# A fused decoder layer on eight cores: the loads of x, the spread of a bias, the place of two statistics and the stores of the outputs are rearranged

### What does this kernel compute?

```python
h = rmsnorm(x, g_mix); z = h @ w_in + b_in             # 1024 -> 7168
glu = a_lin * sigmoid(a_gate)                          # stage A
ya = causal_depthwise_conv31(concat(conv_prev, glu)) + conv_b
ya = silu(layernorm(ya)) @ w_a_out                     # stage AO
u, v = split(gelu(zb)); v = layernorm(v)               # stages V and U
mixed = einsum('gts,bnsgc->bntgc', tril(w_s), v) + b_s # 8 groups, 128 x 128
yb = (u * mixed) @ w_b_out                             # stage B
m = sigmoid(g_a) * ya + sigmoid(g_b) * yb              # stage GATES
x = x + m @ w_o                                        # stage O
x = x + square(relu(rmsnorm(x) @ w_ff1)) @ w_ff2       # F1, F2
x = x + sigmoid(rmsnorm(x) @ w_ple_gate + b) * (p @ w_ple)   # G, PE
y = rmsnorm(x, g_final)
# outputs: y, the last 30 glu rows (window), the normalised v
```

### Which lines change?

The second half of x is loaded by SyncE's queue behind the first half, ahead of the weights, and not by ScalarE's. The chunk mixer's bias b_s was read by a DMA that wrote it to all 128 partitions in stage V; now 4 KB go to one partition at the start, two matmuls with a row of constants inside the warm-up spread it over the partitions into PSUM, and four copies of ScalarE put it into gb, to which the mixer's results are added in place. The taps and the state are loaded behind later chunks, VectorE makes its first low half before any tap and copies the state later, and fewer taps stand ahead of the root of v's variance. The variance of v is taken a tile later, the convolution's mean at tile 44 (it was at 49) and its variance at 51 (it was at 53), with the work of VectorE and ScalarE on them moved to match. The last glu rows are copied aside twice by GpSimd and stored by SyncE's queue after v. y is scaled and stored in four pieces, alternately from two queues.

```diff
-WARM_UP = 20
+WARM_UP, BS_AT = 20, 16
+TAPS_BEHIND, STATE_BEHIND = 3, 5
+Y_ROWS = 2
-AUX_AT = {"v_mean": 31, "v_var": 35, "turn0": 42, "turn1": 42, "turn2": 43,
-          "mix0": 44, "mix1": 45, "mix2": 47, "mix3": 48, "c_mean": 49, "c_var": 53,
+AUX_AT = {"v_mean": 31, "v_var": 36, "turn0": 42, "turn1": 42, "turn2": 43,
+          "c_mean": 44, "mix0": 44, "mix1": 45, "mix2": 47, "mix3": 48, "c_var": 51,
...
+        window_aside = relu.rearrange("p k t -> p (k t)")[:, 0:window_cols].rearrange("p (s k t) -> p s k t", s=2, k=KD)
+        window_kept = gated[:, KB - KD:, :].rearrange("p k t -> p (k t)")[:, 0:window_cols].rearrange("p (s k t) -> p s k t", s=2, k=KD)
+        bs_row = prod[0:1, 0, :, :].rearrange("p g t -> p (g t)")
+        bs_rows = acc[:, EARLY_BANKS:BANKS, :].rearrange("p b (g t) -> p (b g) t", t=CHUNK)
...
@@ SyncE
             load_x(sp, 0)
+            load_x(sp, 1)
...
-                if c == PIECEWISE:
+                if c == TAPS_BEHIND:
                     sp.dma_start(taps[:, :, :], io["taps"]).then_inc(taps_loaded, 16)
+                if c == STATE_BEHIND:
                     sp.dma_start(state_rows, io["state"]).then_inc(hist_loaded, 16)
             sp.wait_ge(v_copied, 2)
             sp.dma_start(io["v"], v_kept[:, :, :]).then_inc(v_stored, 16)
-            half_k = KD // 2
-            sp.wait_ge(y_done, 1)
-            sp.dma_start(io["y"][:, 0:half_k, :], y[:, 0:half_k, :]).then_inc(y_stored, 16)
+            sp.wait_ge(window_moved, 2)
+            sp.dma_start(io["window"], window_kept).then_inc(glu_stored, 16)
+            for n in (0, 2):
+                rows = slice(n * Y_ROWS, (n + 1) * Y_ROWS)
+                sp.wait_ge(y_done, n + 1)
+                sp.dma_start(io["y"][:, rows, :], y[:, rows, :]).then_inc(y_stored, 16)
@@ TensorE
-            for _ in range(WARM_UP):
+            for n in range(WARM_UP):
+                if n == BS_AT:
+                    pe.wait_ge(bs_row_loaded, 16)
+                    for half in range(2):
+                        last = pe.matmul(acc[:, EARLY_BANKS + half, :], ones_d[0:1, :], bs_row[:, half * 512:(half + 1) * 512], start=True, stop=True)
+                    last.then_inc(bs_spread, 1)
                 pe.matmul(aux[:, 1, 0:P], ones_d[:, :], ones_b[:, :], start=True, stop=True)
@@ ScalarE
-            load_x(act, 1)
+            act.dma_start(bs_row, io["bs_p"]).then_inc(bs_row_loaded, 16)
...
                 act.activation(xg[:, k, :], x[:, k, :], ACT.Copy, scale=col(G_MIX, k)).then_inc(xg_done, 1)
+            act.wait_ge(bs_spread, 1)
+            for n in range(2):
+                act.activation(gb[:, 2 * n:KB:3, 0:CHUNK], bs_rows[:, n:GROUPS:2, :], ACT.Copy, scale=float(D)).then_inc(bs_placed, 1)
+            for n, rows in enumerate((slice(0, P // 2), slice(P // 2, P))):
+                act.activation(gb[rows, 1:KB:3, 0:CHUNK], bs_rows[rows, n:GROUPS:2, :], ACT.Copy, scale=float(D)).then_inc(bs_placed, 1)
             root("norm1")
...
-                    act.dma_start(bs_p[:, :, :].rearrange("p g t -> p (g t)"), io["bs_p"].partition_broadcast(P)).then_inc(bs_loaded, 16)
...
-                if i == KB - 1:
-                    act.wait_ge(window_copied, 2)
-                    act.dma_start(io["window"], window_rows).then_inc(glu_stored, 16)
...
-            act.wait_ge(y_done, 2)
-            act.dma_start(io["y"][:, KD // 2:, :], y[:, KD // 2:, :]).then_inc(y_stored, 16)
+            for n in (1, 3):
+                rows = slice(n * Y_ROWS, (n + 1) * Y_ROWS)
+                act.wait_ge(y_done, n + 1)
+                act.dma_start(io["y"][:, rows, :], y[:, rows, :]).then_inc(y_stored, 16)
@@ GpSimd
+            pool.wait_ge(window_copied, 2)
+            pool.wait_ge(tile_done, GATE_TILES[-1] + 1)
+            pool.tensor_copy(window_aside, window_rows).then_inc(window_moved, 1)
             pool.wait_ge(a_done, KD)
...
+            pool.wait_ge(m_done, KD)
+            pool.wait_ge(window_moved, 1)
+            pool.tensor_copy(window_kept, window_aside).then_inc(window_moved, 1)
@@ VectorE
-            dve.wait_ge(taps_loaded, 16)
-            dve.wait_ge(hist_loaded, 16)
-            dve.tensor_copy(glu[:, :, SAMP:SAMP + HIST], state_rows.rearrange("p (k t) -> p k t", k=KD)).then_inc(hist_placed, 1)
-            dve.wait_ge(hist_placed, 1)
...
-            dve.wait_ge(taps_loaded, 16)
-            taps_of((0, 1), 3)
             low_half(0, 0)
             low_half(0, 1)
-            taps_of((0, 1), 4)
+            dve.wait_ge(taps_loaded, 16)
+            dve.wait_ge(bs_placed, 4)
+            taps_of((0, 1), 2)
             for q in range(1, N_EARLY):
                 for part in range(2):
                     low_half(q, part)
                     early_sum(EARLY_TILES[2 * q - 2 + part])
+                if q == 1:
+                    dve.wait_ge(hist_loaded, 16)
+                    dve.tensor_copy(glu[:, :, SAMP:SAMP + HIST], state_rows.rearrange("p (k t) -> p k t", k=KD)).then_inc(hist_placed, 1)
...
-            taps_of((0, 1), TAPS - 13)
-            taps_of((3, 4, 5), 14)
+            taps_of((0, 1), TAPS - 8)
+            taps_of((3, 4, 5), 10)
             dve.wait_ge(v_done, KB)
             sum_tiles(vt, N, KB, vsq)
...
             sum_tiles(vsq, N, KB, vsq)
-            taps_of((3, 4, 5), 7)
+            taps_of((3, 4, 5), 3)
             inverse("v_var")
...
-            taps_of((3, 4, 5), TAPS - 26)
+            taps_of((3, 4, 5), TAPS - 18)
...
+            wait_aux(dve, "c_mean")
+            mean = aux_bank("c_mean")
+            dve.tensor_tensor(xa[:, :, :], conv[:, :, :], over_tiles(mean[:, 0:N], KD), ALU.subtract).then_inc(c_centred, 1)
             dve.wait_ge(u_done, KB)
             for q in range(4):
+                if q == 2:
+                    dve.wait_ge(c_squared, 1)
+                    sum_tiles(sq, N, KD, sq)
...
-                dve.tensor_tensor(gb[:, 3 * q:3 * q + 3:2, 0:CHUNK], parts[:, 0:4:3, :], bs_p[:, 2 * q:2 * q + 2, :], ALU.add).then_inc(mixed, 1)
+                dve.tensor_tensor(gb[:, 3 * q:3 * q + 3:2, 0:CHUNK], parts[:, 0:4:3, :], gb[:, 3 * q:3 * q + 3:2, 0:CHUNK], ALU.add).then_inc(mixed, 1)
...
             gate_sum(GATE_TILES[0])
-            wait_aux(dve, "c_mean")
-            mean = aux_bank("c_mean")
-            dve.tensor_tensor(xa[:, :, :], conv[:, :, :], over_tiles(mean[:, 0:N], KD), ALU.subtract).then_inc(c_centred, 1)
             gate_sum(GATE_TILES[1])
-            dve.wait_ge(c_squared, 1)
-            sum_tiles(sq, N, KD, sq)
...
+            dve.wait_ge(window_moved, 2)
             for p in range(KF // 2):
...
             dve.wait_ge(v_stored, 16)
+            dve.wait_ge(glu_stored, 16)
...
-            half_k = KD // 2
-            for n in range(2):
-                k = n * half_k
-                dve.tensor_tensor(y[:, k:k + half_k, :], x3_gained[:, k:k + half_k, :], over_tiles(rstd[:, 0:N], half_k), ALU.mult).then_inc(y_done, 1)
+            for n in range(KD // Y_ROWS):
+                k = n * Y_ROWS
+                dve.tensor_tensor(y[:, k:k + Y_ROWS, :], x3_gained[:, k:k + Y_ROWS, :], over_tiles(rstd[:, 0:N], Y_ROWS), ALU.mult).then_inc(y_done, 1)
...
-GB_HIGH_AT, C_SQUARE_AT = 45, 49
+GB_HIGH_AT, C_SQUARE_AT = 45, 44
```

More of the change, by code:

```diff
@@ L91 @@
 AUX = {name: n for n, name in enumerate(
-    ["norm1", "v_mean", "v_var", "turn0", "turn1", "turn2", "mix0", "mix1", "mix2", "mix3",
-     "c_mean", "c_var", "norm2", "norm3", "norm4"])}
-AUX_AT = {"v_mean": 31, "v_var": 35, "turn0": 42, "turn1": 42, "turn2": 43,
-          "mix0": 44, "mix1": 45, "mix2": 47, "mix3": 48, "c_mean": 49, "c_var": 53,
+    ["norm1", "v_mean", "v_var", "turn0", "turn1", "turn2", "c_mean", "mix0", "mix1", "mix2", "mix3",
+     "c_var", "norm2", "norm3", "norm4"])}
+AUX_AT = {"v_mean": 31, "v_var": 36, "turn0": 42, "turn1": 42, "turn2": 43,
+          "c_mean": 44, "mix0": 44, "mix1": 45, "mix2": 47, "mix3": 48, "c_var": 51,
           "norm2": FIRST["F1"] + 3, "norm3": FIRST["G"] + 2}
@@ L278, in build @@
         vt, vsq = sb("vt", [KB, N]), sb("vsq", [KB, N])
-        v_tok, wm, bs_p = sb("v_tok", [C_B]), sb("wm", [GROUPS, CHUNK]), sb("bs_p", [GROUPS, CHUNK])
+        v_tok, wm = sb("v_tok", [C_B]), sb("wm", [GROUPS, CHUNK])
         ws, ws_prod = sb("ws", [KB, DEC_S, DEC_S]), sb("ws_prod", [KB, DEC_S, DEC_S])
@@ L303, in build @@
         window_rows = pe_out.rearrange("p k t -> p (k t)")[:, 0:2 * KD * HIST].rearrange("p (s k t) -> p s k t", s=2, k=KD)
+        window_cols = 2 * KD * HIST
+        window_aside = relu.rearrange("p k t -> p (k t)")[:, 0:window_cols].rearrange("p (s k t) -> p s k t", s=2, k=KD)
+        window_kept = gated[:, KB - KD:, :].rearrange("p k t -> p (k t)")[:, 0:window_cols].rearrange("p (s k t) -> p s k t", s=2, k=KD)
         a = conv
@@ L329, in build @@
         sig_done, lin_done, halo_made, glu_done = sem("sig_done"), sem("lin_done"), sem("halo_made"), sem("glu_done")
```

(20 more changed lines are left out.)

### Where does the old version spend its time?

The page is one execution under the profiler, slowest core; times in us unless marked ns, Lnnn a source line. Parts: engine busy times, 40 slices in busy tenths (PEclk is TensorE's granted clock), DMA queues, the critical chain, the costliest instruction groups (busy, mean ns, idle before and its releaser), DMA issues.

```text
span 289.8 us, 6698 instructions; the slowest of 8 cores (288.3 to 289.8 us)
## 1 busy us (share of the span) xinstructions
PE 278.7 (96%) x2634; PEld 271.8 (94%) x2634; DVE 253.9 (88%) x503; ACT 205.2 (71%) x413; POOL 95.0 (33%) x116
## 2 busy tenths in 40 slices
PE   8799999999899998999999999999999999999992
PEld 8798999999899998999999999999999999999991
DVE  1579999999999797989469989999999999994884
ACT  3446799997959725968057794867769688875383
POOL 1082355986690032001135460332625110120000
PEclk9999999999999999999999999999999999999999
DMA  6999999999999999999999999999999999997001
GB/s 163 314 331 326 344 338 325 325 254 353 318 331 347 304 341 343 339 297 335 326 344 325 292 337 338 327 334 310 343 337 330 330 339 329 347 345 294 0 2 75
DMA packets 13711, 87.16 MB, mean 301 GB/s; under 512 B 1648, under 2 KB 2416, under 8 KB 3824
## 3 DMA queue, kind: packets, MB, share of 16 engines
q1 hardware_dynamic: 12384, 84.51, 87.9%
q10 hardware_dynamic: 1296, 2.23, 2.9%
HBM read 85.13 MB, written 1.60 MB: 299 GB/s over the span
## 4 chain that ended last, share of the span: by engine, by line
PE 47%; DVE 34%; issue 6%; ACT 6%; POOL 3%; DMA 3%; DVEq 0%; POOLq 0%; ACTq 0%
PE acc L506 19%; PE acc L531 17%; DVE w_lo L1076 16%; PE acc L539 9%; DVE acc L1068 3%; DMA x<-x_in 3%; DVE halves L1273 3%; DVE relu L1278 2%; ACT vn L797 2%; DVE f L1153 1%; DVE vsq L1001 1%; DVE sq L1001 1%; ACT w_hi L705 1%; PE aux L586 1%; POOL h_hl L940 1%
## 5 line engine op out<-in xcount | busy, mean ns | idle before, releaser
L1076 DVE SCALAR_TENSOR_TENSOR w_lo<-weights_ring,w_hi 128x1024 f16<-128x1024 f32 x94 | 116.5, 1277 | 3.0 <-ACT w_hi L705 3.0
L705 ACT ACTIVATE w_hi<-weights_ring 128x1024 fp32r<-128x1024 f32 x94 | 93.6, 1045 | 10.0 <-PE acc L539 6.1
L506 PE MATMUL acc<-h,weights_ring 128*128 128x132 f32 (+1 forms) x608 | 71.1, 276 | 0.0
L506 PEld LDWEIGHTS acc<-h,weights_ring 128*128 128x128 f32 x608 | 70.0, 189 | 0.0
L1068 DVE SCALAR_TENSOR_TENSOR acc<-glu,pt,acc 128x128 f32<-128x128 f32 x145 | 38.3, 342 | 0.0
L531 PE MATMUL acc<-f_hl,w_hi 128*128 128x264 f32 x256 | 35.4, 290 | 0.2 <-DVE f L1153 0.2
L531 PE MATMUL acc<-xg_hl,w_hi 128*128 128x264 f32 x224 | 33.9, 293 | 0.1
L531 PEld LDWEIGHTS acc<-f_hl,w_hi 128*128 128x128 f32 x256 | 32.2, 189 | 0.4 <-POOL f_hl L963 0.4
L963 POOL TENSOR_TENSOR f_hl<-f,f_hl 128x264 fp32r<-128x264 f32 x16 | 19.1, 1195 | 34.1 <-ACT f L866 34.1
L531 PEld LDWEIGHTS acc<-xg_hl,w_hi 128*128 128x128 f32 x224 | 28.8, 189 | 0.3 <-DVE relu L1278 0.3
L736 ACT ACTIVATE prod<-glu,pt 128x128 f32<-128x128 f32 x90 | 28.8, 396 | 0.0
(11 more groups left out here) (153 smaller groups left out, 430.5 us busy)
## 6 DMA issues: line engine op xcount, KB each, us to landing
weights_ring<-weights_in SPq DMA_DIRECT2D x77, 1024.0 KB, 15.1
weights_ring<-first_tiles_in SPq DMA_DIRECT2D x4, 512.0 KB, 9.9
v_out<-v_kept SPq DMA_DIRECT2D x1, 792.0 KB, 18.6
wm<-ws_t_in ACTq DMA_DIRECT2D x1, 512.0 KB, 10.6
bs_p<-bs_p_in ACTq DMA_DIRECT2D x1, 512.0 KB, 19.5
x<-x_in SPq DMA_DIRECT2D x1, 324.0 KB, 4.2
x<-x_in ACTq DMA_DIRECT2D x1, 324.0 KB, 8.0
y_out<-m SPq DMA_DIRECT2D x1, 264.0 KB, 2.1
```

Source lines behind the costliest of these rows:

```text
L506: last = pe.matmul(bank(j, n), w, operand(k), start=k == 0, stop=k == depth - 1)
L705: act.activation(high, raw, ACT.Copy, scale=UP).then_inc(w_hi_done, 1)
L1076: dve.scalar_tensor_tensor(out=lower, in0=raw, scalar=UP, in1=high.bitcast(F32), op0=ALU.mult, op1=ALU.subtract).then_inc(w_lo_done, 1)
```

### How long did it take before?

| what | value |
|---|---|
| median, lowest | 291.63 us, 291.52 us |
| profiled execution: time, span of the slowest core | 291.53 us, 289.8 us |
| spans of the 8 cores | 288.3 to 289.8 us |
| TensorE matmul busy | 278.7 us (96%) |
| TensorE weight load busy | 271.8 us (94%) |
| VectorE busy | 253.9 us (88%) |
| ScalarE busy | 205.2 us (71%) |
| GpSimd busy | 95.0 us (33%) |
| moved by DMA | 87.16 MB, mean 301 GB/s |

### Did it help?

The kernel now needs 2.2% more time.

The changed kernel takes 297.63 us (297.51 to 298.35, 4 runs) against 291.57 us before: a ratio of 1.0223, with an interval from 1.0193 to 1.0254. It is slower by 6 us, some 2%. The spans of the cores in the profiled execution are 293.0 to 295.8 us (before: 288.3 to 289.8), and they fall into two classes: about 293.3 us on cores 1, 2, 4 and 7, 294.9 to 295.8 us on cores 0, 3, 5 and 6.

The account below looks back on a forecast made before the run. TensorE was taken as the bound, busy 278.7 of 289.8 us, so only idle time could be regained: 1.8 + 0.5 + 0.1 = 2.4 us, less 0.2 us, gave 2.2 us and 289.4 us, between 288.2 and 291.1 us.

Parts of the forecast that it names:

- That the mean moves for free: Middle: the convolution's mean at its earlier tile was given no cost; its squares were to be summed well before tile 51.
- small shifts on VectorE, which is full until 90 us: Deduction of 0.2 us from the summed gains, for work moved on VectorE.
- That the wait before the variance of the convolution is 0.96 us: Middle: TensorE's last wait for a sum, 0.96 us before the convolution's variance, was to go.
- the 2.4 us: Sum of expected gains: 1.8 us from two variance waits, 0.5 from the low half, 0.1 at the end.
- That the wait before the variance of v goes with a tile's delay: Middle: about 0.8 us of waiting was to go, as v's variance stands a tile (1.8 us) later.
- The start: No gain: earlier x removes a 0.73 us wait, but bias matmuls take about 2.0 us; norm's mean stays at 11.99 us.
- The strongest way to the other side: Late bias row delays the first norm 2 us or more, VectorE passes on no middle gains: 292.6 us.
- The low half before the taps: First low half of a weight made ahead of all taps: TensorE's 0.5 us wait for it goes.
- The stores of y in four pieces: End: four multiplications cost some fixed time, a half-size last store returns a little more: 0.1 us gained.

### Why was the prediction wrong?

The prediction was 289.4 us, between 288.2 and 291.1, and the kernel took 297.6 us. The main cause is in the middle of the kernel. Twenty-four of VectorE's convolution taps (eight on each of three tiles) were moved behind the normalisation of v, twelve of them from ahead of v's last tile, so VectorE finished the sum of the convolution at 99.8 us instead of 94.1 us, while its mean had been moved up to tile 44, which TensorE reached at 95.7 us. TensorE stood still for 4.17 us on every core, and behind that its granted clock was 0.50, on the slowest core for 4.6 us, worth 2.3 us more. With the old spread of the taps alone, cores that kept the full clock (mean above 0.98) ended at 288.7 to 291.5 us instead of 292.1 to 296.6 us; with the bias loaded by DMA as well the kernel took 292.0 us against 290.8 us before.

- **That the mean moves for free.** The prediction took the convolution's mean at tile 44 as free. It priced in the middle only the two waits that the change would take away, those before the variance of v and the variance of the convolution, and gave 0.2 us for "small shifts on VectorE, which is full until 90 us". It never set the end of the sum against the new tile. This was the step that failed. The rows were at hand: before, the sum ended at 94.13 us and TensorE stood at tile 44 at about 96 us, a margin of 1.9 us; and the 12 taps that the change moves from ahead of v's last tile to behind it are 3.1 us at 0.26 us each (21 took 5.51 us). The runs showed a sum 5.7 us late: 0.3 us from where VectorE began the sum of v, the 3.1 us of taps, 0.6 us of waiting for v's mean, and 1.6 us from a slower multiplication. With the old spread and the bias by DMA, the mean still at tile 44, the sum ended 1.9 us ahead of TensorE, and there was no wait.

- **What the new spread of the taps did.** The prediction does not speak of it. Taking 12 taps away from ahead of v's last tile and 12 from ahead of the root of its variance brought the root forward by 2.1 us (80.96 instead of 83.09 us, on a core that had started 2.0 us late). With the bias by DMA, on two cores that both had the first norm's mean at 11.33 us, TensorE began the last tile ahead of the convolution's mean at 91.08 us with the new spread and at 93.90 us with the old one. So the spread gave 2.8 us up to there, and lost 4.17 us and the clock right behind it, since part of VectorE's freed time became idle time: it waited 1.1 us for the last tile of v (0.3 before) and 0.6 us for its mean. And the multiplication behind the root took 3.44 us instead of 1.81 us, beside sums of GpSimd; with the old spread it took 1.81 us and GpSimd's sum beside it 2.35 us (0.73 us where VectorE's multiplication did not run). The Trainium skill, page "GPSIMD Engine Reference", section "Specifications", has the SBUF interfaces of GpSimd shared with VectorE, with contention when VectorE's instruction has two SBUF inputs; the pair of durations agrees with it.

- **That the wait before the variance of the convolution is 0.96 us.** It stood on core 3, the slowest of that one execution. The other seven cores had no such wait: their stage B began at 120.3 to 120.6 us, not at 121.56 us. So 1.0 us of the 2.4 us was a row of one core. The next slowest core ended 0.7 us earlier, at 289.1 us, so even in that execution the time of eight cores could get back 0.7 us at most.

- **That the wait before the variance of v goes with a tile's delay.** It did go, on all eight cores, also on those where TensorE was early (v's mean at 68.22 us on core 1, 69.45 before). But the tile's delay was not enough for it: with the old taps and the bias by DMA it came back as 0.4 us on core 0, with 1.0 us for a PSUM bank and 0.6 us for the turned v behind it, both from ScalarE, and the gain of the start, 1.7 us by v's mean, ended there. With the old spread VectorE is busy with taps until 65.3 us; with the new one it began the sum of v at 62.9 us, and the three waits were absent.

- **The start.** Nothing was expected of it. The two bias matmuls took 1.98 us (2.0 predicted), x came early enough, and ScalarE's copies did fit in. On four cores the forecast held (11.99 us): mean of the norm at 11.5 to 11.9 us. On the other four the granted clock fell to 0.50 behind the bias matmuls and the mean stood at 14.0 to 14.2 us, which puts these cores 1.3 us or more behind the others at the end. The forecast left the clock out. The strongest way to the other side had named a delay of 2 us at this place and a total of 292.6 us, but from a late load of the bias; there was no such wait.

- **The low half before the taps** removed its wait of 0.5 us, as forecast. **The stores of y in four pieces** gave about what was forecast, 0.1 us: from the first multiplication of y to the end it was 3.9 to 4.3 us on the eight cores before (mean 4.1), 3.7 to 4.1 us in the changed kernel (mean 3.9) and 3.8 to 4.1 us with the old taps and the bias by DMA (mean 3.9), which is hardly clear of the scatter. Two pieces on one queue took 1.0 us to issue, one piece before 0.3 us.

What stays open: the last 0.4% (1.2 us) of the kernel with the old taps and the bias by DMA. Its slowest cores are those that waited 1.5 us for the first weights, now behind both halves of x, but this was not tried by itself. Nor was a spread tried that keeps VectorE free ahead of v's sum and leaves fewer taps behind the root.

### What carries over to other kernels?

When a statistic is moved to an earlier tile, write down three times from the trace: when its input is ready, when the matmul engine comes by, and how much work of the producing engine the same change shifts across that point. An engine off the critical path that is busy nearly all the time passes on what is reordered across that point: here its margin was 1.9 us, and the sum came 5.7 us later, of which 3.1 us were taps moved across. A wait of some 4 us in one piece also costs the clock behind it, where the same wait in three pieces did not; and a wait read from the slowest core should be looked for on the other cores before it enters a sum.

### What did the runs show of the hardware?

The granted clock of TensorE fell from 1.00 to 0.50 at about 9.3 us on half of the cores behind two matmuls with one row of input and 512 columns (1.98 us), though TensorE showed as busy for the whole time; with nine matmuls of 128 rows and 128 columns in their place it fell on none of eight cores. Whether it is the row or the few, long matmuls was not separated. The cores where it fell had begun these matmuls at 7.22 to 7.43 us, those where it held at 6.38 to 6.75 us. It was 1.00 again from about 13 us on. The Trainium skill, page "TensorE: Matmul & The Clock Gate", section "What's actually happening", has the gate follow how busy TensorE has been of late. The wait of 4.17 us agrees; the start differs, since there the busy share in the records was 1.00 and the clock fell all the same, so the busy time in the records did not tell where the clock would fall.

Behind the long wait the clock was 0.50 from 99.9 to about 104.5 us on the slowest core, and the 2.3 us that this costs is more than half of the wait. Three waits of 1.03, 2.00 and 1.12 us within 16 us left it at 1.00.
